# A mixer and FFN kernel on eight cores: dense products of a block placed anew beside its convolutions, scalar chain and decays

### What does this kernel compute?

```python
h = adaln(x, g_norm_mix, shift_m, scale_m)          # x: 4 x 8192 x 1024
p = h @ w_in                                        # 1024 -> 3592
gate_b, gate_c, h_conv, q, k, v, z, a, bt = split(p)
ya = gate_b * causal_depthwise_conv(gate_c * h_conv, conv_w_mix)   # 3 taps
ya = grouped_rms_norm(ya)
q, k, v = split(silu(causal_depthwise_conv([q, k, v], conv_w_qkv))) # 4 taps
q, k = l2_normalize(q), l2_normalize(k)             # 4 heads of 128
beta = sigmoid(bt);  g = -exp(a_log) * softplus(a + dt_bias)
o = chunked_gated_delta_rule(q, k, v, g, beta)      # state 128 x 128 per head
y = [ya, rms_norm(o) * silu(z)] @ w_out
x = x + gate_m * y
h = adaln(x, g_norm_ffn, shift_f, scale_f)
x = x + gate_f * ((silu(h @ w_gate) * (h @ w_up)) @ w_down)        # hidden 2816
return adaln(x, g_norm_final, shift_o, scale_o)
```

### What does the change do?

Two things. First, in blocks 9 to 15 the one `weave` becomes three: the z products, the last `norm_x` and all four norm transposes beside the convolutions and squares of k, q and v; then the h and c products beside the scalar chain; then `conv_m`, `gate_b` and `gate_y` beside `rows`, the decays and `attn`. The steps are the same. On TensorE the order is now (H, C, GB for `proj_h`, `proj_c`, `gate_b`; ck is `conv_k` with t and h):

```diff
--- before.py
+++ after.py
@@ -485,7 +485,10 @@
                 n2, n2T = norm_steps(p, 1)
                 yield from op[:2] + [n2[0], op[2], n2[1], n2[4], op[3], n2[2], n2[5], n2[3], n2[6]]
                 rest = proj_rest(b)
-                yield from weave(rest[:2] + [n2[7]] + rest[2:-4] + n2T + rest[-4:], prep + dec)
+                at = prep.index(("scal0", b))
+                yield from weave(rest[:2] + [n2[7]] + rest[2:4] + n2T, prep[:at])
+                yield from weave(rest[4:13], prep[at:])
+                yield from weave(rest[13:], dec)
                 yield from norm_later(weave(ffn_steps(p), sum(chunk_steps(b, 3), []), [("gap",)] * 2 + nxt_n + [("gap",)] + nxt_T + [("gap",)] * 4))
                 late = [("final_x", p, 3)]
             p = NB - 1
@@ -863,9 +866,9 @@
             issued = [0]
             xin_free = {}
 
-            def weights(key):
+            def weights(key, ahead=NSLOT):
                 i = slot_of[key]
-                while issued[0] < min(i + NSLOT, len(plan)):
+                while issued[0] < min(i + ahead, len(plan)):
                     n = issued[0]
                     (src, nk, wd), cast, _ = plan[n]
                     if cast == "fold":
@@ -969,6 +972,10 @@
                                  in_=bass.AP(lane_dr.tensor, lane_dr.offset + k * 16 * 256, [[16, 16], [256, 16], [1, 16]])
                                  ).then_inc(*T_in.dma(b))
 
+            def halo_in(b):
+                if b == LP:
+                    weights(("pj", b, 0), 2)
+
             def proj(b, t, h):
                 if h == 0 and (full(b) or t == 0):
                     weights(("pj", b, t))
@@ -1002,7 +1009,7 @@
                 sp.dma_start(out=out_v[b - nblk_pre][:, tt, :], in_=X[:, tt, :]).then_inc(*x_out[tt].dma(b))
 
             do = {"setup": setup, "ada_load": ada_load, "fold": fold, "x_load": x_load, "decay": decay, "lane_in": lane_in,
-                  "lane_out": lane_store, "lane_T": lane_T_, "proj": proj, "proj_h": proj_h,
+                  "lane_out": lane_store, "lane_T": lane_T_, "halo_in": halo_in, "proj": proj, "proj_h": proj_h,
                   "gate_b": gate_b, "z_gate": z_gate, "out_proj": out_proj, "ffn_g": ffn_g,
                   "ffn_down": ffn_down, "final_x": final_x}
             for step, *at in steps:
```

### Where does the old version spend its time?

The page is one execution under the profiler, slowest core; times in us unless marked ns, Lnnn a source line. Parts: engine busy times, 40 slices in busy tenths (PEclk is TensorE's granted clock), DMA queues, the critical chain, the costliest instruction groups (busy, mean ns, idle before and its releaser), DMA issues.

```text
span 2791.6 us, 49410 instructions; the slowest of 8 cores (2747.3 to 2791.6 us)
## 1 busy us (share of the span) xinstructions
PE 2411.9 (86%) x16040; PEld 1311.7 (47%) x16040; DVE 1323.2 (47%) x2785; ACT 992.2 (36%) x1661; POOL 278.2 (10%) x573
## 2 busy tenths in 40 slices
PE   4768776776786999999999999999999999999888
PEld 2434444444554454454545444554544445454443
DVE  1236655565657345534634553463445346435622
ACT  1424344443553432252244225224422522441221
POOL 3101001010001110110011011001101100110100
PEclk9889878977897989999998999999899989989999
DMA  8955677655422335534461643436154434524443
GB/s 192 179 106 134 138 170 186 143 123 145 130 57 83 121 88 162 169 101 137 121 197 56 186 155 122 139 121 196 55 172 154 138 108 151 183 58 142 168 135 128
DMA packets 361171, 380.29 MB, mean 136 GB/s; under 512 B 80944, under 2 KB 314672, under 8 KB 360928
## 3 DMA queue, kind: packets, MB, share of 16 engines
q1 hardware_dynamic: 350688, 355.78, 42.2%
q0 software_dynamic: 10240, 21.35, 6.2%
HBM read 364.35 MB, written 52.95 MB: 149 GB/s over the span
## 4 chain that ended last, share of the span: by engine, by line
PE 63%; DVE 10%; DMA 10%; issue 7%; SPq 5%; ACT 3%; POOL 1%; DVEq 1%; ACTq 0%; POOLq 0%
PE ps L573 25%; PE ps L848 10%; PE ps L819 4%; PE ps L579 3%; PE ps L552 3%; SPq L968 3%; PE ps L614 3%; DMA ring<-w_ada 2%; DMA xin<-x_pre 2%; DMA arena<-lane_dr 1%; PE ps L562 1%; PE ps L705 1%; PE ps L625 1%; DMA arena<-b_bc 1%; PE ps L723 1%
## 5 line engine op out<-in xcount | busy, mean ns | idle before, releaser
L573 PE MATMUL ps<-arena,ring 128*128 128x512 bf16 x2816 | 637.4, 382 | 1.5 <-DVE arena L1241 1.5
L573 PE MATMUL ps<-h1T,ring 128*128 128x512 bf16 (+1 forms) x1888 | 432.9, 381 | 31.7 <-DMA ring<-win_bf 11.4
L573 PEld LDWEIGHTS ps<-arena,ring 128*128 128x128 bf16 x2816 | 270.9, 98 | 305.8 <-issue 10.5
L848 PE MATMUL ps<-ring,arena 128*128 128x512 bf16 x1408 | 338.2, 389 | 0.0
L573 PEld LDWEIGHTS ps<-h1T,ring 128*128 128x128 bf16 x1888 | 181.8, 101 | 232.0 <-issue 53.3
L1780 ACT ACTIVATE arena<-ps 128x512 f32<-128x512 f32 x176 | 105.1, 597 | 448.7 <-PE ps L573 448.7
L1558 DVE TENSOR_TENSOR arena<-ps,arena 128x512 bf16<-128x512 f32 x176 | 120.8, 688 | 239.5 <-PE ps L573 223.5
L848 PEld LDWEIGHTS ps<-ring,arena 128*128 128x128 bf16 x1408 | 135.0, 100 | 143.6 <-issue 15.6
L1442 DVE TENSOR_TENSOR arena<-ps,cmb 128x512 bf16<-128x512 f32 x192 | 131.4, 685 | 98.5 <-PE ps L705 96.9
L1019 POOL TENSOR_TENSOR st<-st,prm 128x1 f32<-128x1 f32 (+2 forms) x192 | 157.0, 818 | 28.7 <-POOL st L1073 0.8
L705 PE MATMUL ps<-arena 128*128 128x128 bf16 x768 | 83.0, 237 | 67.8 <-DMA arena<-lane_dr 49.2
(11 more groups left out here) (203 smaller groups left out, 3546.0 us busy)
## 6 DMA issues: line engine op xcount, KB each, us to landing
ring<-wgu_bf SPq DMA_DIRECT2D x80, 1024.0 KB, 6.8
ring<-win_bf SPq DMA_DIRECT2D x59, 1024.0 KB, 6.9
ring<-wdn_bf SPq DMA_DIRECT2D x32, 1024.0 KB, 6.6
xin<-x_own SPq DMA_DIRECT2D x48, 512.0 KB, 5.6
ring<-w_ada SPq DMA_DIRECT2D x10, 2048.0 KB, 11.6
xin<-x_pre SPq DMA_DIRECT2D x32, 512.0 KB, 7.2
ring<-wout_bf SPq DMA_DIRECT2D x16, 1024.0 KB, 12.2
out<-arena SPq DMA_DIRECT2D x32, 512.0 KB, 3.1
```

What stands on the lines that cost most here:

```text
L573: mm = pe.matmul(t[:, 0:n], lhsT=wt[:, kc, j * P:(j + 1) * P], rhs=hT[:, kc, c0:TB], start=(kc == 0), stop=(kc == 7))
L848: mm = pe.matmul(psk(("fd", b, hf, tt))[:], lhsT=actT[:, J, tt * P:(tt + 1) * P], rhs=rtile(("d", b, hf, G))[:, j, :], start=(J == 0), sto ...
```

### What were the times without the change?

| | us |
|---|---|
| three runs | 2780.7, 2785.3, 3115.3 |
| median | 2785.3 |
| the profiled execution | 2793.0 |
| its span on the slowest core (7) | 2791.6 |
| spans of the eight cores | 2747.3 to 2791.6 |

### Faster or slower?

The kernel now needs 2.9% less time.

The changed kernel took 2698.9 us (median of 4 runs, 2693.7 to 2709.1) against 2783.0 of the kernel before: ratio 0.971, 95% interval 0.967 to 0.976. The profiled execution took 2696.4 us. Some executions of both kernels show one die at a lower clock and are left out of every ratio here.

The account below looks back on a forecast made before the run. TensorE bounds the own blocks, with a stall and low clock before the FFN. Stage 59.6 us or less against 69.4, 10.5 x 7 = 73, plus 7.5 for the load: 2785 - 81 = 2704 us, range 2684 to 2744.

Parts of the forecast that it names:

- Stage A and B: Blocks 9 to 15: A, up to the last v convolution, 19.6 us; B, h and c products beside the scalar chain, 16.0.
- The 0.3 us allowed to `rows`: Blocks 9 to 15, after `conv_m` 0: `rows` waits at most 0.3 us for VectorE's subtraction and cast of `scal3` 1.
- Stage C: Blocks 9 to 15, mixer convolutions, `gate_b`, `rows` and decay/attn pairs: 21.4 us, plus 1.1 of waits in two of four columns.
- better spacing: Four decay/attn pairs of a block: their 2.91 us each may hold short bank waits; up to 1.1 us returned.
- Part two: Block 7, first two q ring loads issued earlier: gain 5 to 9 us, 7.5 taken; `st_p` and lane return still wait.
- the lower end: Block 7, gain of only 5 us: the 8 scattered lane loads meet the third and fourth ring loads on the queues.
- The first part: Profile reading, blocks 9 to 15: TensorE stalls 5.47 us before `rows` (block 10), then clock 0.50 for 13.80 us.
- rival 3: Wait before `conv_m` 0 sets off low clock, light columns hold it through the decay stage: 2851 us; chance 0.04.
- Round trips in stage C (1): VectorE and ScalarE turns bind the decay columns, 7 us each for 5.3: gain of 33 us, 2752; chance 0.13.
- The chain late as before (2): Scalar chain keeps its length, `rows` waits 1.5 to 3 us more, clock falls in some blocks: 2739; chance 0.05.
- The load of no use (4): Block 7's earlier ring load does nothing: 7.5 us less gain, beside any other rival; chance 0.1.
- The rule on transposes: Norm transposes among convolutions: by the rule each group takes twice as long, 15 us less gain; the sum ignored it.

Follow-up runs that it names:

- the filled one: Changed kernel with the last two norm transpose groups moved behind the last c product, where `conv_m` 0 waits; 0.969 to the kernel before, 2695.4 us.
- light tail: Changed kernel with all four `gate_b` and `conv_m` run before the decay/attn pairs, no dense product between those; 0.988 to the kernel before, 2748.3 us.
- norms early: Kernel before with one weave kept and early ring load, only the four norm transpose groups moved behind the z products; 0.982, 2747.7 us.
- bare chain: Changed kernel with h and c products moved among the convolutions, so the scalar chain runs with nothing beside it; 0.986 to the kernel before, 2746.7 us.

### Why was the prediction right, and which of its steps were not?

**The sum.** Forecast 2704 us, measured 2699; the order 73 us, measured 73.3 over the stages and some 71 by the kernel that has it alone; the load 7.5, measured 6.9 in block 7 in the mean of the cores and some 6 by the kernel that has it alone.

**Stage A and B.** 19.6 us forecast for A, 19.4 measured (a norm transpose group takes 0.44 us from start to next start, not the 0.53 that half of a row's length gave); 16.0 and a wait of 1.2 for B, 17.2 measured (1420.4 to 1437.56). The wait of `conv_m` 0 for VectorE's last product, worked out as 1.2 us, is 1.19; the filled one of 0.34 shows it to be on the path. The 0.3 us allowed to `rows` behind it did not appear, nor any idle of the first decay.

**Stage C.** 21.4 + 1.1 us forecast, up to 1.1 less for better spacing. 22.75 measured (1437.56 to 1460.3), with 1.2 us of idle for the 1.1 forecast, but in waits of 0.15 to 0.3 us over all columns and not of 0.5 in two; the return for spacing is the term that was mis-sized, and none of it came. The 58.5 of the forecast's lower end was reached only when the new wait was filled.

**Part two.** What is late next was named rightly: `st_p` 3 us (2.89) and the lane return. The 8 loads now go out behind the third and fourth ring loads. From the first of them to `merge_y` it is 11.2 us in the mean of the cores, for 10.3 before: the reason that was given for the lower end came, with 0.9 us. (SyncE's row for them is 8.38 us on core 0, for 8.84 on the same core before; on core 7 it went from the 6.91 of the earlier trace rows to 10.01.)

**The step that failed: where the low clock comes from.** The first part says that the stall drags the low clock behind it, and rival 3 would have the new wait set it off. The fall does lie in the stall: in all 56 blocks of the kernel before the clock fell 1.0 to 2.9 us ahead of `rows`, while TensorE stood still. But the stall is not the only way to it. The kernel with the light tail has no such stall and loses the clock in every block. In the kernel before only one dense product, `gate_b` 3, stood among the four decays. With the norms early, where `rows` waits 2.46 us for 5.47 and two `gate_b` stand among the decays, 5.6 us of low clock a block are left. The forecast of 1.00 came true because the same edit puts a `gate_b` in every column; for that part of the gain, the number was right by luck. I had one dense product written down only as something against rival 3 (it brought the clock back), and that reading does not hold in the block that it was taken from: in block 10 the clock was back at 1260.37, and `gate_b` 3 began at 1260.48. Even in the changed kernel one block in seven of cores 0 and 6 had a stretch of low clock. Why there, and what brings the clock back, is open.

**The step that was incomplete: the chain's length.** I took its 11 us as fixed and asked whether TensorE had 10 us of work beside it. The forecast of no stall held for that reason: the chain is as long as before, 11.8 us, and TensorE has work up to `rows`. But the length is not fixed. The chain takes 3.9 us by itself, and the rest is what is woven in with it: `gate_b` in the kernel before, the products of h and c in the changed one, which VectorE can only take as TensorE delivers them. By the account I gave, in which more of TensorE's work beside the chain is safer, all dense products beside the chain would have been the best order; it was the worst, above the kernel before, with 9.6 us of idle time a block; the rest of its excess is low clock, as its decays stand last and alone.

**The rivals.** Round trips in stage C (1) did not bind: stage C took 22.75 us, where that rival wanted 28. The chain late as before (2): it did come as late behind the sums as before, 11.8 us, but `rows` did not wait, as c 3 and `conv_m` 0 stand ahead of it. Low clock through stage C (3): not in the changed kernel, but the light tail shows its mechanism, 14 us at 0.54, without a stall. The load of no use (4): it is worth 6.9 us in the traces, and no more than its interval lets one tell.

**The rule on transposes.** In block 11 a group of 8 norm transposes takes 0.44 us from start to next start (1413.94 to 1414.38), among convolutions at clock 1.00, which is the full rate (0.055 us each). By the rule of the Trainium skill (TensorE: Matmul & The Clock Gate, Part 4: PE-mode transpose), that the full clock does not engage for transposes, it would have been twice as long; the trace decides against it here. Whether transposes count towards keeping the clock, no run here shows, as convolutions stand on both sides of each group.

### What carries over to other kernels?

To shorten a latency chain, first read how long it is by itself, then list what stands between its steps in each in-order queue: another chain with a round trip there can cost more than missing work on TensorE (TensorE was idle 9.6 us of a stage with all dense products first, 4.2 with nothing beside the chain). Put dense products between light ones rather than in a group of their own: in this kernel that is worth 5 us a block, and 4.2 of them show in the granted clock, not in any wait. Where an eviction must be waited for, look for a small step of the same stage to place there.

### What did the runs show of the hardware?

In block 11 of the light tail the granted clock fell from 1.00 to 0.50 with no wait above 1.44 us, while TensorE was busy 2.56 of 4 us on products of 48 or 128 rows by 128 columns; over the next 14 us of the same products, 13.72 of them busy, it was 0.54. So in this stretch busy time alone did not hold the clock. In the kernel before it fell inside the 5.5 us in which TensorE stood still, in all 56 blocks. It was back at 1.00 behind the first `gate_b` (eight matmuls of 512 columns, 3.39 us) in block 12 of the bare chain, but in block 10 of the kernel before it was back 0.1 us ahead of `gate_b` 3, behind light products alone. Eight norm transposes of 128 x 128 among convolutions took 0.44 us at clock 1.00. SyncE's row for eight scattered loads was 6.9 to 8.8 us long in the kernel before, and 7.1 to 10.0 in the changed one, where two ring loads go out just ahead of them.
